# One product for the bias rows, and two score products moved between the halves of the last gate product

**Profile.** How to read it: one execution, slowest core, us unless ns; L and a number is a source line. 1 busy time by engine, 2 the same in 40 slices (tenths; PEclk the granted TensorE clock), 3 DMA queues, 4 the chain that set the end, 5 groups by cost and what they waited for, 6 DMA issues and landing times.

```text
span 2011.3 us, 25459 instructions
## 1 busy us (share of the span) xinstructions
PE 1883.3 (94%) x9420; PEld 1590.3 (79%) x9420; DVE 1552.1 (77%) x1478; ACT 1150.7 (57%) x1082; POOL 59.8 (3%) x85
## 2 busy tenths in 40 slices
PE   7989879999987899999999999999999998978988
PEld 7988867888766688888888888888888887767766
DVE  6874576888767688898888988988978886766665
ACT  6632034433545476677676676776767765555544
POOL 2000001111110000000000000000000000000000
PEclk9997579999989799999999999999999999989989
DMA  6300027997531499999999999999999993422511
GB/s 223 126 1 32 22 85 280 337 319 275 168 116 43 156 371 344 364 376 335 375 340 363 378 332 379 341 361 379 333 371 348 362 372 109 152 84 77 171 65 63
DMA packets 161945, 489.01 MB, mean 243 GB/s; under 512 B 8178, under 2 KB 13427, under 8 KB 161744
## 3 DMA queue, kind: packets, MB, share of 16 engines
q1 hardware_dynamic: 153536, 458.21, 62.6%
q0 software_dynamic: 8336, 29.81, 4.1%
HBM read 485.36 MB, written 2.62 MB: 243 GB/s over the span
## 4 chain that ended last, share of the span: by engine, by line
PE 55%; issue 9%; DVE 3%; ACT 1%; POOLq 0%; POOL 0%; DVEq 0%; ACTq 0%
PE bank L1141 17%; PE bank L1143 17%; PE bank L1142 17%; PE bank L1621 2%; PE bank L1686 1%; DVE weights_at L1888 1%; PE bank L1631 0%; PE bank L1632 0%; ACT BIG L3234 0%; PE bank L1754 0%; PE bank L1173 0%; DVE x_low L1915 0%; DVE SM L2720 0%; PE bank L1136 0%; ACT weights_at L2830 0%
## 5 line engine op out<-in xcount | busy, mean ns | idle before, releaser
L2479 DVE TENSOR_TENSOR expert_weights_low<-BIG,expert_weights_high 128x2048 fp32r<-128x2048 f32 x336 | 750.2, 2287 | 55.7 <-ACT expert_weights_high L3112 55.4
L3112 ACT ACTIVATE expert_weights_high<-BIG 128x2048 fp32r<-128x2048 f32 x336 | 625.6, 1922 | 66.2 <-DMA BIG<-in_o_moe_up 38.3
L1141 PE MATMUL bank<-expert_weights_high,expert_x_high 128*128 128x512 f32 x896 | 352.4, 393 | 2.4 <-DVE expert_x_low L2544 2.3
L1143 PE MATMUL bank<-expert_weights_low,expert_x_high 128*128 128x512 f32 x896 | 350.0, 391 | 0.0
L1142 PE MATMUL bank<-expert_weights_high,expert_x_low 128*128 128x512 f32 x896 | 349.9, 391 | 0.0
L1888 DVE TENSOR_TENSOR weights_at<-BIG,weights_at 128x2048 fp32r<-128x2048 f32 (+2 forms) x100 | 219.1, 2191 | 82.1 <-ACT weights_at L2830 79.7
L2830 ACT ACTIVATE weights_at<-BIG 128x2048 fp32r<-128x2048 f32 (+2 forms) x100 | 183.6, 1836 | 164.2 <-DMA BIG<-in_e_ffn_down 36.1
L1141 PE MATMUL bank<-weights_at,x_high 128*128 128x512 f32 (+2 forms) x608 | 243.8, 401 | 22.5 <-DVE weights_at L1888 9.8
L1142 PE MATMUL bank<-weights_at,x_low 128*128 128x512 f32 (+2 forms) x608 | 239.3, 394 | 0.0
L1143 PE MATMUL bank<-weights_at,x_high 128*128 128x512 f32 (+2 forms) x608 | 239.0, 393 | 0.0
L1141 PEld LDWEIGHTS bank<-expert_weights_high,expert_x_high 128*128 128x128 f32 x896 | 168.8, 188 | 36.8 <-DVE expert_x_low L2544 2.4
(11 more groups left out here) (402 smaller groups left out, 2309.6 us busy)
## 6 DMA issues: line engine op xcount, KB each, us to landing
BIG<-in_o_moe_gate SPq DMA_DIRECT2D x112, 1024.0 KB, 5.1
BIG<-in_o_moe_up SPq DMA_DIRECT2D x112, 1024.0 KB, 5.4
BIG<-in_o_moe_down SPq DMA_DIRECT2D x112, 1024.0 KB, 5.2
BIG<-in_w_ada POOLq DMA_DIRECT2D x48, 512.0 KB, 5.0
BIG<-in_w_in SPq DMA_DIRECT2D x20, 1024.0 KB, 5.0
BIG<-in_o_w_qkv SPq DMA_DIRECT2D x12, 1024.0 KB, 5.0
BIG<-in_e_w_in SPq DMA_DIRECT2D x10, 1024.0 KB, 5.2
BIG<-in_e_ffn_gate SPq DMA_DIRECT2D x10, 1024.0 KB, 6.3
```

What stands on the lines that cost most here:

```text
L1141: mm(b, high_l, high_r, start=start, stop=False, skip_group_check=not check)
L1143: last = mm(b, high_l, low_r, start=False, stop=stop, skip_group_check=not check)
L2479: tt_(E_WL[q % E_SLOTS], half(q % E_SLOTS), E_WH[q % E_SLOTS].bitcast(F32), SUB).then_inc(w_low, 1)
L3112: f(E_WH[q % E_SLOTS], half(q % E_SLOTS), ACT.Copy).then_inc(w_high, 1)
```

**Timings so far.**

| | before |
|---|---|
| median time (3 runs, 2014.45 to 2019.46) | 2014.52 us |
| the profiled execution's own time | 2013.15 us |
| its span in the trace | 2011.3 us |
| TensorE (PE) busy | 1883.3 us, 94% |
| VectorE (DVE) busy | 1552.1 us, 77% |
| ScalarE (ACT) busy | 1150.7 us, 57% |
| granted TensorE clock, mean | 0.951 of full speed |
| the first hybrid layer | about 1690 to 1848 us of the span |
| bias products | from 175.3 us |

**Reference program.**

```python
def hybrid_layer(x, c, positions, ...):
    mod = jax.nn.silu(c) @ w_ada + b_ada
    shift, scale, gate = jnp.split(mod[:, None, :], 3, axis=-1)
    h = rms_norm_2(x, norm_g) * (1 + scale) + shift
    z = h @ w_in
    c_q, c_kv, k_rope, g_mla, q_b, k_b, v_b, g_moba = jnp.split(z, list(IN_OFFSETS), axis=-1)
    o_mla = mla_attention(c_q, c_kv, k_rope, positions, ...)
    o_moba = moba_attention(q_b, k_b, v_b, moba_q_g, moba_k_g, rel_bias)
    y = jnp.concatenate([jax.nn.silu(g_mla) * o_mla, jax.nn.silu(g_moba) * o_moba], axis=-1) @ w_out
    return x + gate * y

# in moba_attention, scores of one head: query i, key j <= i
s = (q @ k.T) * scale + rel_bias.T[head, rel_bucket(i - j)]
```

**Change tried.** The eight bias products with 128 equal rows each become one product with eight rows (one for each head), with one copy by ScalarE in place of eight. The DMA to DRAM then repeats each row 128 times.

In each hybrid layer the two gate chunks change places (5, then 1). VectorE makes the low part of the first half of chunk 1 ahead of `mla_scaled`, and that of the second half after it; both used to come after it. The moba heads 1 and 3 are taken out of their banks inside `mla_scaled`, ahead of its last part. TensorE now makes the first half of chunk 1, the `mlaT` transposes, scores(0) and scores(1), and then the second half; the two score products used to come after it. The `mlaT` transposes take turns in two banks where they had four. The gate of chunk 1 is copied by VectorE and gets its silu from ScalarE late, behind the last unit of attention.

```diff
-Z_ORDER = [0, 2, 3, 4, 1, 5]
+Z_ORDER = [0, 2, 3, 4, 5, 1]
...
-    for h in range(NE):
-        add(("bias", h), "a")
+    add("bias", "a")
...
-        z_chunk(1)
+        z_chunk(5)
         for u in range(4):
-            add(("mobaT", l, u), "av"[u % 2], 4 + u)
+            add(("mobaT", l, u), "av"[u % 2], 2 + u)
         for u in range(8):
-            add(("mlaT", l, u), "av"[u % 2], 4 + u % 4)
-        z_chunk(5)
+            add(("mlaT", l, u), "av"[u % 2], 4 + u % 2)
         pair_scores(0)
         pair_scores(1)
+        z_chunk(1)
...
-            for i in range(2):
-                rows = scratch.rearrange("q (h i) -> q h i", h=NE)[:, 4 * i:4 * i + 4, 0:BIAS_ROW]
-                pool.dma_start(rows, ROWB[i]).then_inc(bias_saved, 16)
+            rows = scratch.rearrange("h (q i) -> h q i", q=P)
+            pool.dma_start(rows, ROWB[0:NE, :].unsqueeze(1).broadcast_to([NE, P, BIAS_ROW])).then_inc(bias_saved, 16)
...
-            for h in range(NE):
-                b = fill(pe, ("bias", h))
-                mm(b[:, 0:BIAS_ROW], s_relb[0:32, h:h + 1].broadcast_to([32, P]), BUCK[0:32, :],
-                   start=True, stop=True).then_inc(filled, 1)
+            b = fill(pe, "bias")
+            mm(b[0:NE, 0:BIAS_ROW], s_relb[0:32, :], BUCK[0:32, :], start=True, stop=True).then_inc(filled, 1)
...
+                def first_scores(j):
+
+                    if j:
+                        mla_heads()
+                        wait_taken(pe, ("mobaT", l, 2))
+                        wait_taken(pe, ("mobaT", l, 3))
+                        scores(0)
+                        scores(1)
...
-                z_chunk(1)
+                z_chunk(5)
...
-                z_chunk(5, mla_heads)
-                wait_taken(pe, ("mobaT", l, 2))
-                wait_taken(pe, ("mobaT", l, 3))
-                scores(0)
-                scores(1)
+                z_chunk(1, first_scores)
...
                     V(tt_(keys, keys, bc(roots[:, :, 8:16], 3, [P, TT, 8, 96]), MUL))
+                    for u in (1, 3):
+                        b = take(v, ("mobaT", l, u)).rearrange("p (g t) -> p g t", g=2)
+                        V(ts(QKTB[:, 2 * u:2 * u + 2, :], b, prm("moba_columns", 2 * l + u // 2), None, MUL), ev)
                     mla_turned(1)
...
                 z_out(4)
+                low()
                 mla_scaled()
-                low(2)
-                for u in (1, 3):
-                    b = take(v, ("mobaT", l, u)).rearrange("p (g t) -> p g t", g=2)
-                    V(ts(QKTB[:, 2 * u:2 * u + 2, :], b, prm("moba_columns", 2 * l + u // 2), None, MUL), ev)
+                low()
...
                 masked(0)
                 masked(1)
+                for m in range(TT):
+                    V(d.tensor_copy(ZB[:, m, ZG:ZG + BANK], take(v, ("z", l, 1, m))), ev)
...
-                heads_gated(0, ZG, 1)
+                v.wait_ge(mla_gate, l + 1)
+                heads_gated(0, ZG)
...
-            for h in range(NE):
-                A(f(ROWB[h // 4][:, h % 4, :], take(act, ("bias", h))[:, 0:BIAS_ROW], ACT.Copy),
-                  ea)
+            A(f(ROWB[0:NE, :], take(act, "bias")[0:NE, 0:BIAS_ROW], ACT.Copy), ea)
...
+                high(2)
                 root(3 * l + 3, qk_sums, qk_roots, s_qk[:, 0:32])
-                high(2)
-                z_out(1)
+                z_out(5)
...
-                z_out(5)
                 exponentials(0)
...
+                wait_taken(act, ("z", l, 1, 1))
+                A(f(ZB[:, :, ZG:ZG + BANK], ZB[:, :, ZG:ZG + BANK], ACT.Silu), mla_gate)
                 x_out(("yT", l), units=(0, 1))
```

More of the change, by code:

```diff
@@ L308, in z_chunk @@
             for m in range(TT):
-                add(("z", l, c, m), "a" if c in (1, 5) else "av"[m], 2 * (Z_ORDER.index(c) % 2) + m)
+                add(("z", l, c, m), {1: "vv", 5: "aa"}.get(c, "av")[m],
+                    (6 if c == 1 else 2 * (Z_ORDER.index(c) % 2)) + m)
         def pair_scores(u):
@@ L504, in build @@
     halves = make_halves(I)
-    scratch = nc.dram_tensor("bias_rows", (P, W * NE), F32, kind="Internal").ap()
+    scratch = nc.dram_tensor("bias_rows", (NE, P * BIAS_ROW), F32, kind="Internal").ap()
     ctx = ExitStack()
@@ L634, in build @@
         o_ready = sem("o_ready")
+        mla_gate = sem("mla_gate_ready")
         moe_in = sem("moe_input_ready")
@@ L753, in build @@
         DS = v3(R(6144, 512), 4)
-        ROWB = [v3(R(18944, 4 * BIAS_ROW), 4), v3(R(23040, 4 * BIAS_ROW), 4)]
+        ROWB = R(23040, BIAS_ROW)
         BUCK = R(25500, BIAS_ROW)
@@ L1066, in _ @@
                         .then_inc(lru_w_loaded, 16)
-            wait_taken(pool, ("bias", NE - 1))
-            for i in range(2):
-                rows = scratch.rearrange("q (h i) -> q h i", h=NE)[:, 4 * i:4 * i + 4, 0:BIAS_ROW]
-                pool.dma_start(rows, ROWB[i]).then_inc(bias_saved, 16)
-            pool.wait_ge(bias_saved, 32)
+            wait_taken(pool, "bias")
+            rows = scratch.rearrange("h (q i) -> h q i", q=P)
+            pool.dma_start(rows, ROWB[0:NE, :].unsqueeze(1).broadcast_to([NE, P, BIAS_ROW])).then_inc(bias_saved, 16)
+            pool.wait_ge(bias_saved, 16)
             pool.wait_ge(lru_done, 1)
-            pool.dma_start(BIAS[:, :, :], bass.AP(scratch.tensor, 127, [[W * NE - 1, P], [W, NE], [1, T]]))\
+            pool.dma_start(BIAS[:, :, :], bass.AP(scratch.tensor, 127, [[BIAS_ROW - 1, P], [P * BIAS_ROW, NE], [1, T]]))\
                 .then_inc(bias_loaded, 16)
@@ L1730, in z_chunk, with mla_heads @@
                     by_token(("z", l, c), ("z", l, c), HEAD0 if c == 0 else BANK, ready)
-                def mla_heads(j):
-                    if j == 0:
-                        return
+                def mla_heads():
                     pe.wait_ge(mla_ready, l + 1)
@@ L2733, in values_out, with heads_gated @@
                           bc(rcb, 3, [P, TT, 2, 64]), MUL), ev)
-                def heads_gated(at, z, c):
-                    wait_taken(v, ("z", l, c, 1))
+                def heads_gated(at, z):
                     V(tt_(O2[:, :, at:at + 512], O2[:, :, at:at + 512], ZB[:, :, z:z + 512], MUL), o_ready)
@@ L2777, in _ @@
                     elif u == 4:
-                        heads_gated(512, ZGB, 5)
+                        wait_taken(v, ("z", l, 5, 1))
+                        heads_gated(512, ZGB)
                     elif u == 6:
                         x_out(("yT", l), units=(2, 3))
-                heads_gated(0, ZG, 1)
+                v.wait_ge(mla_gate, l + 1)
+                heads_gated(0, ZG)
                 x_out(("yT", l), units=(0, 1))
@@ L2959, in _ @@
             high()
-            act.wait_ge(bias_saved, 32)
+            act.wait_ge(bias_saved, 16)
             def hidden_high(c):
@@ L3214, in z_out @@
                         return
-                    for m in range(TT if c in (1, 5) else 1):
+                    for m in range(TT if c == 5 else 1):
                         A(f(ZB[:, m, c0:c0 + n], take(act, ("z", l, c, m))[:, 0:n],
-                            ACT.Silu if c in (1, 5) else ACT.Copy), ea)
+                            ACT.Silu if c == 5 else ACT.Copy), ea)
                 def moba_squares(q):
```

**Predicted.** Each touched stretch was taken as bounded by TensorE or what it waits for. Bias 5.9 us plus two hybrid layers 14.4 us made 20.3 us, or 1994.2 us, shaded to 1996 us, range 1990 to 2005 us.

**Effect.** Faster: a run takes 1.2% less time than it did.

| | before | changed |
|---|---|---|
| median time | 2015.36 us (4 runs, 2014.45 to 2019.46) | 1991.16 us (4 runs, 1989.31 to 1991.85) |
| ratio to before, 95% interval | | 0.9875 [0.9858, 0.9892] |
| span of the profiled execution | 2011.3 us | 1988.7 us |

The kernel is 24.2 us faster by the medians. The forecast was 1996 us, with a range of 1990 to 2005 us.

The account below looks back on a forecast made before the run.

Parts of the forecast that it names:

- the bias: First layer: eight bias products, 6.75 us of TensorE's queue, become one of about 0.85 us, giving about 5.9 us.
- The hybrid layers: Both of TensorE's waits in each hybrid layer end; scores(2) starts 7.2 us sooner, and two layers give 14.4 us.
- transposes of the heads start: Hybrid layer: heads come later by one split and moba copies, yet transposes start at about 1767.6, some 4.7 us sooner.
- VectorE is through the second half's split (its low part): Hybrid layer: VectorE takes the first transpose bank only after this split, until about 1769.9.
- transposes take, with two banks: Hybrid layer: two banks for four and 0.8 us for each copy make the transposes 6.2 us, where they took 3.8 us.
- scores(2) start: Hybrid layer: scores(2), at 1788.40 before, should start near 1781.2, 7.2 us sooner.
- wait for the first exponentials: TensorE's second wait in a hybrid layer, 4.93 us, would be covered by the second half's 5.8 us of products.
- late silu: Hybrid layer: the later silu falls into idle time of ScalarE; no size given.
- The shading: Whole kernel: 1994.2 us shaded to 1996 us, since part of a shift may be lost behind loads and in attention.
- The strongest way to the other side: Late heads, two banks and late silu lose each layer some 4 us: about 2017 us; within 0.3% 0.04, slower 0.03.
- the first wait: Hybrid layer: TensorE's 3.23 us wait for the low part of the last chunk's first half ends with the early split.

**Why the prediction was right, and where its sum was short.**

**The measured outcome** is 24.2 us less (2015.36 to 1991.16 us). It has two causes of about equal weight: one bias product in place of eight, which leaves the products behind it at full clock, and two waits of TensorE gone from each hybrid layer. Each was shown by a kernel with that part alone. With only the single bias product the kernel took 2000.46 us where the kernel before took 2012.86 us on the same chip, 12.4 us less. With only the new order of the hybrid layers it took 1999.86 us, 13.0 us less (15.5 us by the ratio).

**The step that was mis-sized is the bias.** The prediction counted eight products turned into one, 6.75 us to about 0.85 us, and so 5.9 us. The products did give 5.9 us (6.68 to 0.73 us in the traces). But from the first bias product to VectorE's first step of the scan the time fell from 24.3 to 10.1 us, 14.2 us. The other 8.2 us are the granted clock of TensorE. Before, the clock fell to 0.50 (1.2 GHz) during the bias products (0.80 in their mean), and the 32 products behind them (ZV and OV) ran at that level: 13.84 us, and the scan's first product 3.78 us. With one bias product they ran at 1.00 (2.4 GHz): 7.29 and 2.14 us, which is 6.55 + 1.64 us less. The profile before held the clue. These 32 products stood right behind the bias at a clock of 0.50, and the stretch was priced as if only the removed instructions could change.

**That the bias products pull the clock down early** was shown by two kernels that differ only in what seven added products read. With seven more products of 32 rows ahead of the single one, the following 32 took 13.85 us at 0.50, and the kernel 2000.56 us. With seven of 128 rows and as many columns they took 7.29 us at 1.00, and the kernel 1991.19 us. ScalarE's seven copies were in neither, so they have no part in it. The two sets differ in their rows and in the values that they read, and these runs don't show which of the two it is, nor why the chip grants a lower clock after the one and not after the other. The Trainium skill, in "TensorE: Matmul & The Clock Gate", Part 1 on the clock gate, has the gate follow how busy TensorE has recently been. The traces agree in so far as the same 32 products got either level by what ran ahead of them. They don't agree that busy time alone decides, as a trace counts it: TensorE had no gap in either set of added products (6.26 of 6.26 us with 32 rows, 5.35 of 5.35 us with 128), and it was busy for 13.84 of 13.84 us at 0.50.

**The hybrid layers were forecast step by step, at 14.4 us**, and the trace of the changed kernel has 7.2 + 6.9 = 14.1 us. With the 8.9 us by which this stretch starts earlier added back:

| step, first layer | forecast | measured |
|---|---|---|
| transposes of the heads start (1772.29 us before) | 1767.6 us | 1767.7 us |
| VectorE is through the second half's split (its low part) | 1769.9 us | 1770.0 us |
| transposes take, with two banks | 6.2 us | 6.8 us |
| scores(2) start (1788.40 us before) | 1781.2 us | 1781.8 us |
| wait for the first exponentials (4.93 us before) | covered | none |
| late silu | in idle time | 5.46 us of idle time behind it |

The transposes are the step that was too low: between two of its 0.75 us copies VectorE waited 0.81 us for the next transposes, which the 0.8 us for each copy left out. So scores(2) came 6.6 us sooner and not 7.2 us. The layer still gave 7.2 us. Behind the second wait the clock had been low, and it no longer is: the eight instructions of scores(2) took 1.65 us before and 0.93 us after, a gain that the prediction didn't count.

The size of 14 us is that of one trace. From the start of the first hybrid layer (1689.57 us before) to VectorE's last step (2006.19 us before) the traces have:

| kernel | us | less than before |
|---|---|---|
| before | 316.6 | |
| single bias product alone | 316.7 | none |
| whole change | 302.5 | 14.1 |
| new hybrid layers alone | 305.0 | 11.6 |
| whole change and seven more products of 32 rows at the bias | 304.9 | 11.7 |
| whole change and seven more products of 128 rows at the bias | 305.7 | 10.9 |
| whole change, first scores put back behind the gate chunk | 315.4 | 1.2 |
| whole change, early split put back behind the head scaling | 316.6 | none |

The layers are the same program in four of these kernels, and they gave 10.9 to 14.1 us. The forecast of 14.4 us is just above the upper end of that.

The two orders, first scores between the halves and the split ahead of the head scaling, were needed together. With the first scores put back behind the gate chunk a wait of 5.19 us returned, and with the early split put back behind the head scaling (and ScalarE's roundings behind its root) one of 6.09 us. By the runs each of the two took about 10 us from the gain (ratios to before of 0.9926 and 0.9925, where the whole change has 0.9875). By the traces either left next to nothing of the layers' gain, since the costs of the change, two banks for the transposes and more VectorE work ahead of the heads, stay in both.

**The shading was the wrong way.** The prediction took its sum of 20.3 us down to 18.5 us, for a shift that might be lost behind loads or in the attention loop. Neither is seen in the trace: through the experts, from 660 to 1740 us, the lead stayed at 8.1 to 8.9 us. In the changed kernel's trace 4.2 us were given back between 640 and 660 us, where unchanged products ran at half clock from about 625 to 631 us and from 645 to 648 us. The kernel with only the bias changed kept its lead there (12.7 us ahead on both sides), and its program is the same up to that point, so this return belongs to the run and not to the change.

**That the time lies in the range is in part luck.** The two stretches gave 14.2 + 14.1 = 28.3 us in the trace. Taken from 2014.5 us that is 1986.2 us, below the range of 1990 to 2005 us. The 4.2 us given back ahead of the experts, and 1.7 us by which the changed kernel was already late ahead of the bias, in code that is the same in both, brought it back in.

**The strongest way to the other side** was that late heads, two banks and the late silu would cost each layer 4 us more than they give. The stall of the banks is real (6.8 us of transposes for 3.6 us), but it was 3.2 us against some 9.6 us: two waits of 3.23 and 4.93 us, and about 1.4 us that the gate chunk's first half lost to a lower clock behind the first wait (7.2 us from its first product to the transposes, where the second half took 5.8 us).

**What to carry to other kernels.**

When work is taken away from TensorE, look at the granted clock of the work that stays behind it. If it is 0.5 there, the change may be worth more than the removed products: here 8.2 us beside 5.9 us. Whether it will be higher after the change is for a run to show: behind seven added products of one kind it was 0.50, behind seven of another kind 1.00. Where an engine waits for a chain through other engines, put ready work of about the same length between the request and the use (5.8 us of products over a wait of 4.93 us), and undo each reordering by itself, since two of them can hold one gain together. Compare the same stretch in several traces before a size is believed: one hybrid stretch gave 10.9 to 14.1 us in four of them.

**What the runs showed of the hardware.**

The repeated rows go to DRAM much more slowly than the full tiles did. These are the lines of DMA issues, KB each and us from issue to landing, before and then changed:

```profile
bias_rows<-BIG POOLq DMA_DIRECT2D x2, 768.0 KB, 4.4
```

```profile
bias_rows<-BIG POOLq DMA_DIRECT2D x1, 1536.0 KB, 32.9
```

The same 1,536 KB read from eight partitions took 32.9 us, where two DMAs of 768 KB that read 128 partitions took 4.4 us each in the median. It costs nothing here: issued at 178.7 us, it has landed at 211.6 us, and the load that reads it back is issued at 233.0 us. The Trainium skill, in "SBUF — State Buffer", section "Door 1: The DMA port swizzle", gives a DMA the ports that its partitions reach, at about 27.2 GB/s each, and partitions 0 to 7 reach two. An estimate from that page is 1,572,864 bytes / 54.4 GB/s = 28.9 us, and 30.9 us with the roughly fixed 2 us of its section "The DMA setup-cost knee". The trace has 32.9 us, 2 us above that. The two forms also differ in the repeated source and in their number of DMAs, and from 185.03 to 187.17 us the DMA engines were busy for 0.49 of their time at 52 GB/s in all. That the ports are the cause isn't shown by these runs.

TensorE ran at half clock without a gap: before the change it was busy for 13.84 of 13.84 us at a granted clock of 0.50. In the scan of the changed kernel, from 187.17 to 236.97 us, it was busy for 42.89 of 49.80 us at 0.51.

Equal code doesn't get an equal clock in every execution: unchanged products between 625 and 648 us of the changed kernel's trace took 0.63 us in two stretches, where the kernel before and the one with only the bias changed ran them at 1.00.
